# Turned first norm with modulation as columns, and latent projections first in the second layer

**Trace summary.** The page is one execution under the profiler, slowest core; times in us unless marked ns, Lnnn a source line. Parts: engine busy times, 40 slices in busy tenths (PEclk is TensorE's granted clock), DMA queues, the critical chain, the costliest instruction groups (busy, mean ns, idle before and its releaser), DMA issues.

```text
span 2086.0 us, 50444 instructions
## 1 busy us (share of the span) xinstructions
PE 1741.6 (83%) x21836; PEld 1112.7 (53%) x21836; DVE 493.6 (24%) x959; ACT 312.3 (15%) x662; POOL 172.9 (8%) x300
## 2 busy tenths in 40 slices
PE   3799788978699998899988199878689997878993
PEld 1679455645466664466545188555456664444552
DVE  0444444544200000000000545555310000000002
ACT  1232311111000000000000233322100000000001
POOL 4300000000000000000000250000000000000000
PEclk9899778988799999999999599889789999999997
DMA  8742233482047999999995577236547999999995
GB/s 289 182 129 71 81 102 101 164 322 101 16 187 258 358 411 406 413 400 403 406 410 236 178 180 195 65 128 218 246 165 288 387 408 407 408 416 407 409 409 206
DMA packets 122951, 551.05 MB, mean 264 GB/s; under 512 B 18498, under 2 KB 46436, under 8 KB 73732
## 3 DMA queue, kind: packets, MB, share of 16 engines
q1 hardware_dynamic: 91092, 487.85, 59.7%
q0 software_dynamic: 17424, 49.67, 8.5%
q10 hardware_dynamic: 14368, 12.59, 2.0%
HBM read 520.98 MB, written 29.07 MB: 264 GB/s over the span
## 4 chain that ended last, share of the span: by engine, by line
PE 63%; DMA 23%; DVE 7%; ACT 3%; issue 2%; SPq 2%; ACTq 0%; POOL 0%; DVEq 0%; POOLq 0%
PE ps L1986 20%; DMA arena<-in_w_down 17%; PE ps L2001 11%; PE ps L1737 7%; PE ps L1907 4%; PE ps L1731 4%; PE ps L1807 3%; PE ps L1688 2%; PE ps L1775 2%; DMA dring<-in_w_mod 2%; PE ps L1966 2%; PE ps L1798 1%; DMA dring<-in_w_in 1%; PE ps L1843 1%; DMA arena<-in_w_gate 1%
## 5 line engine op out<-in xcount | busy, mean ns | idle before, releaser
L1986 PE MATMUL ps<-arena 128*32 128x256 f32 x11264 | 649.2, 387 | 61.4 <-DMA arena<-in_w_gate 37.8
L1986 PEld LDWEIGHTS ps<-arena 128*32 128x32 f32 x11264 | 359.6, 111 | 335.4 <-DMA arena<-in_w_gate 56.7
L2001 PE MATMUL ps<-arena 128*32 128x256 f32 x5632 | 331.5, 384 | 30.0 <-DMA arena<-in_w_down 24.1
L2001 PEld LDWEIGHTS ps<-arena 128*32 128x32 f32 x5632 | 179.3, 111 | 159.1 <-issue 41.7
L1651 DVE TENSOR_TENSOR arena<-arena,ps 128x256 f32<-128x256 f32 x88 | 33.2, 417 | 803.2 <-ACT arena L1047 803.1
L1047 ACT ACTIVATE arena<-ps 128x256 f32<-128x256 f32 x88 | 29.0, 381 | 559.8 <-PE ps L1986 559.8
L1737 PE MATMUL ps<-hT_hi,sub_hi 128*128 128x512 f32 (+2 forms) x240 | 88.9, 371 | 11.4 <-DVE sub_lo L1243 10.5
L1645 DVE COPY arena<-ps 128x512 f32<-128x512 f32 x46 | 31.8, 690 | 248.7 <-PE ps L1966 248.7
L819 POOL COPY idx<-idx 64x1 int32 x44 | 7.8, 177 | 987.6 <-PE ps L1966 987.6
L1243 DVE TENSOR_TENSOR sub_lo<-dring,sub_hi 128x768 fp32r<-128x768 f32 (+2 forms) x54 | 55.7, 1035 | 143.5 <-ACT sub_hi L889 143.5
L1737 PE MATMUL ps<-hT_hi,sub_lo 128*128 128x512 f32 (+2 forms) x240 | 88.0, 367 | 0.0
(11 more groups left out here) (249 smaller groups left out, 1765.4 us busy)
## 6 DMA issues: line engine op xcount, KB each, us to landing
arena<-in_w_gate SPq DMA_DIRECT2D x128, 1024.0 KB, 13.8
arena<-in_w_up SPq DMA_DIRECT2D x128, 1024.0 KB, 16.2
arena<-in_w_down SPq DMA_DIRECT2D x128, 1024.0 KB, 20.9
dring<-in_w_mod SPq DMA_DIRECT2D x48, 1024.0 KB, 5.5
dring<-in_w_in SPq DMA_DIRECT2D x12, 1536.0 KB, 9.6
yd<-arena ACTq DMA_DIRECT2D x176, 64.0 KB, 7.7
rows<-modd POOLq DMA_DIRECT2D x20, 512.0 KB, 5.8
dring<-in_w_out SPq DMA_DIRECT2D x4, 1536.0 KB, 7.4
```

The lines of the kernel that those rows point to most:

```text
L1986: mm = pe.matmul(psum[j][32 * g:32 * g + 32, at:at + QW], xT3[:, kk, 32 * j:32 * j + 32], w[:, c * D + g * QW:c * D + (g + 1) * QW], start ...
L2001: mm = pe.matmul(psum[3 + j][32 * g:32 * g + 32, 0:QW], gT4[:, j, c, 32 * m:32 * m + 32], w[:, c * D + g * QW:c * D + (g + 1) * QW], start ...
```

**Starting point.**

| | us |
|---|---|
| median of three runs | 2085.45 |
| lowest and highest | 2084.2 and 2091.57 |
| profiled execution, its own time | 2087.82 |
| its span in the profile | 2086.0 |
| TensorE busy in the span | 1741.6 (83%) |
| VectorE busy | 493.6 |
| ScalarE busy | 312.3 |
| GpSimd busy | 172.9 |

**Task.**

```python
s_lat = silu(c); s_ctx = silu(c_ctx)[None]
for l in range(DEPTH):
    mx = split((s_lat @ w_mod[l] + b_mod[l])[:, None, :], 6)
    mc = split((s_ctx @ w_mod[l] + b_mod[l])[:, None, :], 6)
    hx = rmsnorm(x, g_mix[l]) * (1 + mx[1]) + mx[0]
    hc = rmsnorm(xc, g_mix[l]) * (1 + mc[1]) + mc[0]
    px, pc = split(hx @ w_in[l], ...), split(hc @ w_in[l], ...)
    # gated linear attention (bidirectional scan), neighbourhood attention, convolution
    ... @ w_out[l]; x = x + mx[2] * y_x
    # router, top 2 of 16 experts per token
    x = x + mx[5] * moe(...); xc = xc + mc[5] * moe(...)
```

**Modification.** The first layer's norm scales the token rows by the reciprocal deviation alone, TensorE turns them, and they are kept turned in `xT0`. The modulation pieces load into slots of their own in the arena; each result is turned into columns (`mcol`), one value for each channel, and two operations for each group of 128 channels apply it. The write to DRAM and the reading back are gone for the first two parts. Pads are zeroed early in the first layer. In the second layer the jobs run in the order conv gate, conv input, a, q, k, ..., the first jobs use buffers of their own (`sub_first`), latent tiles are turned first, and the context tiles after the third job. The first three weight units of the second layer wait for ring slots only.

```diff
-        xe = dring[:, ND - 1, KD * UW - D:]
+        xe = dring[:, 0, KD * UW - D:]
+        def subs(l):
+            conv_gate, conv_in = [[(nm, i, u) for i in range(2)] for nm, u in (("cg", "c1"), ("ca", "c0"))]
+            low, qk = [("a", None, "c1")], [(nm, i, "qk") for nm in "qk" for i in range(2)]
+            head = qk + conv_gate + low + conv_in if l == 0 else conv_gate + conv_in + low + qk
+            return head + [...]
+        def sub_buffers(l, n):
+            if n >= first_qk(l):
+                return sub_ring[n % 2]
+            return sub_first[2 if n == 4 else n % 2]
...
@@ loads
-            early = [(part, u) for _, part in MOD_EARLY for u in range(MU)]
-            for pu in early[:ND]:
-                mod_load(0, pu)
             for s, src in enumerate((io["x"], io["ctx"])):
                 sp.dma_start(xres[:, 2 * s:2 * s + 2, :], ...)
-            for pu in early[ND:]:
-                mod_load(0, pu)
+            early_load(0)
             for l in range(DEPTH):
-                sp.wait_ge(*(past(f"comb{NT - 1}", l - 1) if l else past("rows_mix1", 0)))
-                dense_load(("in", l, "qk"), wide(w[:, C_QK:C_QK + UW]))
+                if l == 0:
+                    dense_load(("in", l, "qk"), wide(w[:, C_QK:C_QK + UW]))
+                    early_load(1)
                 dense_load(("in", l, "c1"), last_unit)
                 dense_load(("in", l, "c0"), wide(w[:, C_CONV:C_CONV + 256]))
+                if l:
+                    dense_load(("in", l, "qk"), wide(w[:, C_QK:C_QK + UW]))
...
@@ GpSimd
-            mod_parts(MOD_EARLY, first_rows, lambda: small(0))
+            zero_pads(0)
+            small(0)
             for l in range(DEPTH):
-                if l:
-                    pool.wait_ge(*past("arena_free", l))
-                pool.memset(cpad, 0.0).then_inc(*up("padded", l, 0))
-                pool.wait_ge(*past("w_full", "ht", l, "mix", NT - 1, 1))
-                ... zero the pads
-                if l:
-                    small(l)
+                if l == 0:
+                    pool.wait_ge(*past("ht_lo", l, KD - 1))
+                    pool.memset(cpad, 0.0).then_inc(*up("padded", l, 0))
+                else:
+                    pool.memset(cpad, 0.0).then_inc(*up("padded", l, 0))
+                    small(l)
+                    pool.wait_ge(*past("w_full", "ht", l, "mix", NT - 1, 1))
+                    zero_pads(l)
...
@@ VectorE, first layer
+                    did(dve.tensor_scalar(hT[:, t * D:(t + 1) * D], xres[:, t, :], stat[:, 28 + t:29 + t], None, ALU.mult), "xn", t)
...
+            def mod_columns(m):
+                for u in range(MU):
+                    mod_out(*MOD_EARLY[m], u)
+                b = full("mcol", m)[:, 0:2 * P].rearrange("p (i g q) -> p i g q", i=2, g=4)
+                did(dve.tensor_copy(mcol[:, m, :, :].rearrange("p (g i) s -> p i g s", g=4), b[:, :, :, 0:2]), "w_dve", "mcol", m)
...
+                    for kk in range(KD):
+                        for s_ in range(2):
+                            x = xT0[:, kk, s_ * SEQ:(s_ + 1) * SEQ]
+                            did(dve.tensor_scalar(x, x, mcol[:, 0, kk, s_:s_ + 1], mcol[:, 1, kk, s_:s_ + 1], ALU.mult, ALU.add),
+                                *(("h1col", kk) if s_ else ()))
+                        if kk:
+                            low(kk - 1)
+                    low(KD - 1)
...
@@ VectorE norm, second layer
+                if meanwhile:
+                    turned(0)
+                    turned(1)
+                    ready(2)
+                    ready(3)
+                    meanwhile(0)
+                    stats(1)
+                    apply(2)
+                    apply(3)
+                    meanwhile(1)
...
@@ TensorE
+            for t in range(NT):
+                pe.wait_ge(*past("xn", t))
+                ... turn the tile into two banks
+            for m, (ml, part) in enumerate(MOD_EARLY):
                 for u in range(MU):
                     mod_unit(ml, part, u)
+                ... turn the piece into columns
...
+                            if (l, n) == (0, 0):
+                                pe.wait_ge(*past("ht_lo", l, kk))
...
+                lat, rest = range(NX), range(NX, NT)
+                if l:
+                    for t in lat:
+                        turn_rows(l, "mix", t)
+                    turned_in(lat)
                 for n, (nm, i, _) in enumerate(subs(l)):
                     sub_job(n)
+                    if (l, nm, i) == (1, "ca", 0):
+                        for t in rest:
+                            turn_rows(l, "mix", t)
+                    if (l, nm, i) == (1, "ca", 1):
+                        turned_in(rest)
```

More of the change, by code:

```diff
@@ L239, in build, with early_slot @@
         assert ends["states"][1] - ends["ST"][0] >= 2 * KD * P
-        xe = dring[:, ND - 1, KD * UW - D:]
+        sub_first = [split_at(f"first{i}", arena_at + 4 * at, n) for i, (at, n) in enumerate((
+            (ends["nk"][0], KD * P), (ends["nk"][0] - 2 * KD * P, KD * P), (ends["nk"][0] + 2 * KD * P, KD * 2 * LR)))]
+        assert ends["nk"][0] - 2 * KD * P >= 2 * KD * T and ends["nk"][0] + 2 * KD * P + 4 * KD * LR <= ends["nv"][1]
+        xe = dring[:, 0, KD * UW - D:]
+        def early_slot(n):
+            return arena[:, n * 2 * D:(n + 1) * 2 * D]
+        xT_at = 2 * MU * 2 * D
+        xT0 = arena[:, xT_at:xT_at + KD * T].rearrange("p (k t) -> p k t", k=KD)
+        assert xT_at >= KD * T and ends["bias"][0] >= xT_at and xT_at + KD * T <= ends["ST"][0]
         q3 = q.rearrange("p (f t) -> p f t", f=2)
@@ L311, in released @@
                 return past("y_full", l, tiles_out(l)[-1], 1)
-            return past("sub_lo", l, max(n for n, sub in enumerate(SUBS) if sub[2] == u))
+            return past("sub_lo", l, max(n for n, sub in enumerate(subs(l)) if sub[2] == u))
         def tiles_out(l):
@@ L384, in zbuf, with first_qk, sub_reuses @@
             return flat[:, n_g * T:(n_g + 1) * T], flat[:, (4 + n_g) * T:(5 + n_g) * T]
-        SUBS = [("q", 0, "qk"), ("q", 1, "qk"), ("k", 0, "qk"), ("k", 1, "qk"), ("cg", 0, "c1"), ("cg", 1, "c1"),
-                ("a", None, "c1"), ("ca", 0, "c0"), ("ca", 1, "c0")]
-        SUBS += [(nm, i, nm) for nm in ("v", "nq", "gate", "nk", "nv") for i in range(3 if nm in ("nq", "nk") else KD // 2)]
+        def subs(l):
+            conv_gate, conv_in = [[(nm, i, u) for i in range(2)] for nm, u in (("cg", "c1"), ("ca", "c0"))]
+            low, qk = [("a", None, "c1")], [(nm, i, "qk") for nm in "qk" for i in range(2)]
+            head = qk + conv_gate + low + conv_in if l == 0 else conv_gate + conv_in + low + qk
+            return head + [(nm, i, nm) for nm in ("v", "nq", "gate", "nk", "nv") for i in range(3 if nm in ("nq", "nk") else KD // 2)]
+        NSUB = len(subs(0))
+        ZHOOK = 7
+        def first_qk(l):
+            return 0 if l == 0 else 5
+        def sub_buffers(l, n):
+            if n >= first_qk(l):
+                return sub_ring[n % 2]
+            return sub_first[2 if n == 4 else n % 2]
+        def sub_reuses(l, n):
+            return None if n in (0, 1, 4, first_qk(l), first_qk(l) + 1) and not (l == 0 and n == 4) else n - 2
         def sub_key(l, n):
-            nm, i, _ = SUBS[n]
+            nm, i, _ = subs(l)[n]
             return (nm, l) if i is None else (nm, l, i)
         def sub_views(l, n):
-            nm, i, unit = SUBS[n]
+            nm, i, unit = subs(l)[n]
             raw = dring[:, dslot(("in", l, unit)), :]
-            hi, lo = sub_ring[n % 2]
+            hi, lo = sub_buffers(l, n)
             if unit == "qk":
@@ L451, in na_list, with norm_act @@
             return [(h, t) for t in tiles_out(l) for h in range(NH)]
-        def norm_act(act, did, own, l, which, tiles, work=lambda t: None):
+        def norm_act(act, did, own, l, which, tiles, work=lambda t: None, meanwhile=None):
             def sumsq(t):
@@ L745, in small, with zero_pads @@
                                ).then_inc(*dma("toep", l))
[L747 to L753, removed]
-            mod_parts(MOD_EARLY, first_rows, lambda: small(0))
-            for l in range(DEPTH):
-                if l:
-                    pool.wait_ge(*past("arena_free", l))
-                pool.memset(cpad, 0.0).then_inc(*up("padded", l, 0))
-                pool.wait_ge(*past("w_full", "ht", l, "mix", NT - 1, 1))
+            def zero_pads(l):
                 for parts in sub_ring:
@@ L766, in _ @@
                                     ).then_inc(*up("padded", l, 1))
-                if l:
+            pool.wait_ge(*past("fill", "rows"))
+            for ml, part in MOD_EARLY:
+                mod_load(ml, part, "bias")
+                if part == 1:
+                    mod_load(ml, part, "gain")
+            pool.wait_ge(*past("w_full", "scol"))
+            zero_pads(0)
+            small(0)
+            for l in range(DEPTH):
+                if l == 0:
```

(139 more changed lines are left out.)

74 lines of the change are left out of this document (36 added, 38 removed).

**Outcome.** Run time went down by 1.7%.

| | before | after |
|---|---|---|
| median, us | 2085.74 (2084.2 to 2091.57) | 2050.56 (2049.06 to 2053.08) |
| ratio, 95% interval | | 0.9828 (0.9805 to 0.985) |
| profiled execution, its own time and span | 2087.82 and 2086.0 | 2049.28 and 2047.4 |
| mean granted clock | 0.914 | 0.918 |

The medians differ by 35.2 us, the two profiled executions by 38.5 us, their spans by 38.6 us. The engines' work hardly changed (TensorE 1741.6 against 1734.6 us busy, VectorE 493.6 against 494.0): TensorE waits less.

What follows compares the result with a forecast made beforehand. The prediction took TensorE's waits for transfers and VectorE work ahead of each layer's projections as the limit: 2085.5 - 20 - 17 = 2048.5 us, taken as 2050, range 2036 to 2068 us.

Steps and rivals of the forecast that it cites:

- The two sums: Entries of both layers: 20 us saved ahead of the first layer's projections, 17 us ahead of the second layer's.
- The way behind the last modulation piece: First layer's entry: norm and turning happen while pieces load, so the first job ends near 58, not 78 us; saves 20 us.
- no later than now: First layer's entry: 12.6 MB ahead of the last modulation piece at 313 GB/s, landing at about 42 us.
- That the gain stays: After the first layer's entry: TensorE is then full for over 100 us, so the 20 us should stay.
- The narrow jobs: Second layer's entry: four narrow jobs of 3.1 us each move into the gap before projections, saving 12 us.
- pads and splits: Second layer's entry: a further 1 to 2 us saved beside the 12 us of the jobs.
- The wait for projection weights: Second layer: the 27.99 us wait costs TensorE at most 4.6 us and should vanish with three units loaded earlier.
- The strongest way to slower: Both layers: colliding transfers make projections wait one 28 us weight transfer each, 56 us against 37, giving 2104 us; slower 0.03.

**Why the prediction was right.**

The main cause of the gain is that TensorE no longer stands idle at the entries of the two layers. The first layer reaches its first attention product (the first score product of the layer) 19.5 us sooner, at 195.0 instead of 214.5 us from the start. The second layer takes 16.5 us less from the last product of the first layer's experts to its own first attention product, 155.2 instead of 171.7 us. The measured median fell by 35.2 us, to 2050.56 us. Forecast were 20 us in the first layer and 17 us in the second, and 2050 us in all. The two sums held; inside the second one, two terms were off and made up for each other. Point by point:

**The way behind the last modulation piece.** A piece is one of the eight 1 MB loads of modulation weights that the first norm needs. The forecast was that norm and turning no longer stand behind the last piece, that the first projection job therefore ends near 58 instead of near 78 us, and that this gives 20 us. The first job ended at 59.7 instead of 79.2 us, 19.5 us sooner. From the start of the matmuls on the last piece to the first projection it took 29.3 us (42.91 to 72.21) and takes 5.8 us now (44.88 to 50.7). A channel group was estimated at 1.4 us and took VectorE 1.25 us (0.65 for two multiply-adds, 0.60 for a split). What was off is when the last piece lands: "no later than now" was wrong, since it is used 2 us later than before (44.88 against 42.91 us). The sum had counted 12.6 MB at 313 GB/s. By 45 us the queues had moved 15.6 MB (345 GB/s in the first 25 us, 351 in the next 20), where the kernel before had moved 14.2 MB. The 1.5 MB of q and k weights now stand ahead of the second half of the pieces, and the convolution's weights are issued from 23.78 us, while the last pieces are on their way. No run takes these loads away, so their share in the 2 us is not shown.

**Whether the eight slots of their own matter.** Alone they bring little or nothing: with only them added to the kernel before, the time was 2085.35 against 2088.97 us (ratio 0.9984, 0.9967 to 1.0001), and the last piece was used at 42.86 us, no earlier than before. But the shortened way leans on them: with the pieces put back into the three ring slots, ahead of the q and k weights, the span was 7.9 us longer and the first projection came 6.9 us later. Of these, 2.1 us are the last piece itself; for the rest VectorE was held up by the q and k weights, which landed at 51.24 us and which it splits ahead of the last piece's sum.

**That the gain stays.** The forecast had TensorE full for over 100 us behind the first job. It was: busy for 99.3 of the 100 us from 75 to 175 us in the kernel after. With the first layer's part of the change alone, the profiled span fell by 25.1 us and the median by 15.9 us. That kernel's runs scatter by 11 us, and the ratio allows 12 to 25 us. In its trace the second layer's entry took 170.7 us, as before (171.7), and the stages between were no longer than before, so nothing was given back in the profiled run; 5.1 of its 25.1 us lie in a stage that scatters by as much.

**The narrow jobs.** These are the projections that are needed for the 256 latent tokens only. Four were forecast to move into the time in which the context tiles are combined, at 3.1 us each, for 12 us in all, with 1 to 2 us more for pads and splits. The working for the 3.1 us puts eight wide jobs at 23.0 us; the trace before has 46.01 us for them, and only with that number do 32.56 us for three wide and five narrow jobs give 3.1 us for a narrow one. At the full clock a narrow job took 2.85 us. Three of them moved, not four: they run from 1157.19 us, and the fourth starts at 1175.62 us, behind the last tile's turning. That makes 8.6 us. The wait ahead of the first job for pads and its split, which is 3.2 us long with the old order, is gone too, as the q and k jobs it belongs to now come later. The two add up to 11.8 us, an estimate from these rows; with the old job order, the turning of all tiles first and the old split buffers put back, and all loads left early, the second layer's entry took 11.7 us more, and the idle time of 10.3 + 5.3 us around the context tiles returned. So the term for the jobs was too large, the one for pads and splits too small, and that they made up for each other was luck. With the new order and the weights loaded late, but out of the way of the combining, 1.2 us were lost. So the order of the jobs, with what belongs to it, gives 11.7 of the 16.5 us; the other 4.8 us go with the loads and tables.

**The wait for projection weights.** It was forecast to vanish, for 4.6 us, because three units are loaded early. It vanished and was worth about that: a wait of 4.3 us in the kernel with the old second layer, and 4.8 us between the kernel before and the one with the old order and early loads and tables. That the early units are the reason is not shown: with the three units loaded late again, the new order kept and the tables still early, the wait did not come back. The tables (bias rows and small weights) now start 32.6 us behind the last expert product instead of 52.0 us. Behind them in GpSimd's program stands a fill of 6 MB with zeros. In the kernel before it was issued at 1240.97 us and took 39.0 us to land, so it ran beside the whole wait for weights (27.99 us from 1252.76 us); in the kernel after it is issued 21 us sooner, counted from the last expert product. That makes tables and fill the nearest candidate, and the new order another. Early weights with late tables were not tried, so the cause of this part stays open.

**The strongest way to slower.** The fear was a full weight transfer of 28 us in front of the projections of each layer. The transfers do collide: the DMA share stands at 0.96 and 0.99 in the two stretches from 1175 to 1225 us. But TensorE is busy for all of their 50 us. A late transfer did cost much in another way: with the first loads of the second layer made to wait for the last expert rows, and the first split left ahead of the combining, ScalarE stood 25.9 us for weights, the combining began 15.7 us later behind the last expert product, and the whole gain of the second layer was lost (171.5 us). With the same late loads and the split moved behind the latent tiles' norm, it was 156.4 us.

**What to carry to other kernels.**

Where TensorE waits for a vector that scales and shifts its input, do the part that doesn't need the vector first, turn it, and apply the vector as columns on the partitions, group by group, so that the first product needs one group only. Where only part of the rows is needed by some jobs, put those jobs into the time in which the other rows are still being made. Here an instruction that waited for a transfer held up what stood behind it in its engine's program (ScalarE for 25.9 us). Either its data must be there early, or it must stand where the engine would be idle anyway; the second was as good as the first here, to about 1 us (156.4 against 155.2 us for the second layer's entry).

**What the runs showed of the hardware.**

- Issuing a load can take long while many loads are under way. The issue of a small broadcast load (router bias, 64 bytes to each partition) held SyncE's queue for 11.15 us at 7.53 us, behind the first large loads, and for 0.64 us in the kernel after, at 47.5 us. It is not the kind of load alone: in the kernel after, where that load has moved away, the issue of a 1 MB modulation piece at 8.94 us held the queue for 9.71 us. Whether the long issue cost time in the kernel before, where it stood ahead of five pieces, is not shown. From the kernel before and the kernel after:

```profile
7.53 11.15 SPq L567 DMA_DIRECT2D rbias<-in_router_bias  x1
```

```profile
8.94 9.71 SPq L602
```

- The clock: TensorE had the lower of its two levels (0.50 of full speed, 1.2 of 2.4 GHz) from 50 to 56 us in both kernels. In the kernel before, where it turned tiles with gaps until 72 us, the level rose for some 4 us (0.87 and 0.98 in the two stretches from 68 to 72 us) and was low again for the first products from 72 us; in the kernel after, TensorE worked nearly without a gap from 50.7 us and had the full level from 58 us on. The stretches, before and after:

```profile
70.00:72.00 2.00, 0.00 (x0) 0.00 (x0) 1.40 (x3) 1.56 (x2) 2.00 (x5) 0.98 0.14 37
72.00:74.00 2.00, 1.79 (x4) 1.49 (x5) 0.93 (x2) 0.00 (x0) 2.00 (x4) 0.50 0.46 111
```

```profile
54.00:56.00 2.00, 2.00 (x7) 1.43 (x6) 2.00 (x6) 1.01 (x2) 0.00 (x0) 0.50 0.01 4
56.00:58.00 2.00, 1.85 (x7) 1.09 (x5) 2.00 (x5) 1.10 (x2) 0.00 (x0) 0.85 0.00 0
58.00:60.00 2.00, 1.86 (x8) 1.39 (x9) 0.77 (x2) 0.21 (x2) 1.08 (x2) 1.00 0.00 0
```

- Sigmoid (L953) between two square roots (L497) cost ScalarE a table load of 1.28 us each way. In the kernel after, the one ahead of the second square root lies on the chain of waits (1165.76 us); in the kernel before the second square root at 1190.83 us needed none. It is a small price of the new order.

```profile
1161.79 1.28 ACT L953 ACT_TABLE_LOAD   x1
...
1165.76 1.28 ACT L497 ACT_TABLE_LOAD   x1
```
